# Transposes of a hybrid decoder block by DMA transfers on ScalarE's queue instead of TensorE

### What does this kernel compute?

```python
h = rms_norm(x, g_pre)
u, v, z_a, q, f, inp, z_b, a_a, a_b = split(h @ w_in)      # nine blocks of 1024 columns
y_a = (spatial_gating(gelu(u), gelu(v)) * silu(z_a)) @ w_branch_a
forget = lb + (1 - lb) * sigmoid(f)                        # k = 1 - forget, decay = cumulated log(forget)
o = rms_norm(hgrn2_chunked(silu(q) * 128 ** -0.5, k, log(forget), inp))   # state carried along the sequence
y_b = (o * silu(z_b)) @ w_branch_b
x1 = x + rms_norm((sigmoid(a_a) * y_a + sigmoid(a_b) * y_b) @ w_out, g_post)
x  = x1 + rms_norm((p @ w_ple) * sigmoid(x1 @ w_ple_gate + b), g_ple)
```

### What does the change do?

From the second tile on, the h, key and output transposes are DMA transfers that ScalarE issues (`dma_start_transpose`), each 128 x 1024 bf16 from SBUF to SBUF; those of x1 are so in all tiles. TensorE's transposes and the copies out of PSUM remain for h, keys and outputs of the first tile. The consumers wait for the DMA's semaphore in place of the copy's. KF's free layout goes from (j, c, t) to (c, j, t) while it holds keys, so that the keys of one chunk lie together; the first key operation of a tile therefore waits for all eight merges of the tile before. The gain of the outputs is multiplied in place in SBUF after the transfer.

```diff
-    KF4 = KF[:, :, :].rearrange("p j (c t) -> p j c t", c=NB)
+    KF4 = KF[:, :, :].rearrange("p a b -> p (a b)").rearrange("p (c j t) -> p j c t", c=NB, j=8)
...
-            wait_evac(("KT", g, c))
+            if g == 0:
+                wait_evac(("KT", g, c))
+            else:
+                pe.wait_ge(d_kT[c % 2], 16 * (2 * (g - 1) + c // 2 + 1))
...
-                    wait_evac(("hT", g, tb))
+                    if g == 0:
+                        wait_evac(("hT", g, tb))
+                    else:
+                        pe.wait_ge(d_hT[tb], 16 * g)
...
-                        if old and half == 0 and tb == 1:
-                            tr_x1(g - 1, 0)
-                        if old and half == 0 and tb == 3:
-                            tr_x1(g - 1, 1)
-                        if old and half == 1 and tb == 2:
-                            tr_x1(g - 1, 2)
...
-                    wait_evac(("x1T", g - 1, tb))
+                    pe.wait_ge(d_xT[tb], 16 * g)
...
+        def turn_h(g, tb):
+            if tb == 0:
+                full(("AB", g - 1, 7))
+            act.wait_ge(s_hn, 4 * g + tb + 1)
+            act.dma_start_transpose(out=hT[:, :, tb * 128:(tb + 1) * 128],
+                                    in_=hx[tb % 2][:, :]).then_inc(d_hT[tb], 16)
+
+        def turn_x1(g, tb):
+            if tb == 0:
+                full(("sp", g, 7))
+            act.wait_ge(s_x1b, 4 * g + tb + 1)
+            act.dma_start_transpose(out=x1T[:, :, tb * 128:(tb + 1) * 128],
+                                    in_=hx[tb % 2][:, :]).then_inc(d_xT[tb], 16)
+
+        def turn_k(g, c):
+            if c >= 2:
+                full(("kv", g, c - 2, 1))
+            else:
+                full(("kv", g - 1, c + 2, 1))
+            act.dma_start_transpose(out=KTr[c % 2][:, :].rearrange("p (a b) -> p a b", a=8),
+                                    in_=KF[:, 2 * c:2 * c + 2, :]).then_inc(d_kT[c % 2], 16)
+
+        def turn_o(g, c):
+            act.wait_ge(s_on, 4 * g + c + 1)
+            act.dma_start_transpose(out=obT[:, :, c * 128:(c + 1) * 128],
+                                    in_=szb[:, c, :]).then_inc(d_oT[c % 2], 16)
...
             if tb >= 2:                                    # x1_cast
-                b, n = fill[("x1T", g, tb - 2)]
-                act.wait_ge(s_full[b], n)
+                act.wait_ge(d_xT[tb - 2], 16 * (g + 1))
+            elif g + 1 < NT:
+                act.wait_ge(d_hT[tb + 2], 16 * (g + 1))
...
                 x1_cast(g - 1, 0)
+                turn_x1(g - 1, 0)
             if new:
                 decays(g, 0)
                 ev_inp(g, 0)
                 ev_inp(g, 1)
                 if old:
-                    ev_x1(g - 1, 0)
                     x1_cast(g - 1, 1)
+                    turn_x1(g - 1, 1)
...
                 if j == 0:                                 # Q
                     act.wait_ge(s_KF, 4 * g + 4)
+                if j == 0 and g > 0:
+                    turn_k(g, 0)
+                    turn_k(g, 1)
...
             if nxt:
                 for tb in range(NB):
-                    ev_h(g + 1, tb)
+                    turn_h(g + 1, tb)
...
+            if k >= 6:                                     # h_norm
+                dve.wait_ge(d_hT[(k - 2) % 4], 16 * ((k - 2) // 4))
+            if tb < 2 and g >= 2:
+                dve.wait_ge(d_xT[tb + 2], 16 * (g - 1))
...
+                dve.wait_ge(d_oT[c % 2], 16 * (2 * (g - 1) + c // 2 + 1))    # scale_o, g > 0
+                dve.tensor_tensor(out=oc, in0=oc, in1=gain, op=ALU.mult).then_inc(s_ob, 1)
...
-                    if g > 0:
-                        dve.wait_ge(s_mg, 8 * (g - 1) + j + 1)
+                    if g > 0 and j == 0:
+                        dve.wait_ge(s_mg, 8 * g)
```

More of the change, by code:

```diff
@@ L160, in build @@
     d_y = [sem("d_y%d" % tb) for tb in range(NB)]
+    d_hT = [sem("d_hT%d" % i) for i in range(NB)]
+    d_xT = [sem("d_xT%d" % i) for i in range(NB)]
+    d_kT = [sem("d_kT%d" % i) for i in range(2)]
+    d_oT = [sem("d_oT%d" % i) for i in range(2)]
     d_p, d_k, d_s, d_a, d_c, d_g = sem("d_p"), sem("d_k"), sem("d_s"), sem("d_a"), sem("d_c"), sem("d_g")
@@ L167, in build @@
                          "vn", "sv", "yap", "eg2")]
-    s_xe, s_xr, s_lne, s_lnr, s_oe, s_or, s_woe, s_wor, s_x1, s_wge, s_wgr, s_y, s_mg, s_on = [
-        sem(n) for n in ("xe", "xr", "lne", "lnr", "oe", "or", "woe", "wor", "x1", "wge", "wgr", "y", "mg", "on")]
+    s_xe, s_xr, s_lne, s_lnr, s_oe, s_or, s_woe, s_wor, s_x1, s_wge, s_wgr, s_y, s_mg, s_on, s_ob = [
+        sem(n) for n in ("xe", "xr", "lne", "lnr", "oe", "or", "woe", "wor", "x1", "wge", "wgr", "y", "mg", "on", "ob")]
     def two(b):
@@ L274, in transposes, with tr_k, tr_o @@
             m.then_inc(s_full[b], 1)
[L276 to L290, removed]
+        def tr_k(c):
+            pe.wait_ge(s_KF, 4)
+            transposes(("KT", 0, c), [KF4[:, j, c, :] for j in range(8)])
+        def tr_o(c):
+            pe.wait_ge(s_on, c + 1)
+            transposes(("obT", 0, c), [szb[:, c, j * 128:(j + 1) * 128] for j in range(8)])
         def scores(g, c):
@@ L345, in _ @@
         for tb in range(NB):
-            tr_h(0, tb)
+            pe.wait_ge(s_hn, tb + 1)
+            transposes(("hT", 0, tb), [hx[tb % 2][:, kc * 128:(kc + 1) * 128] for kc in range(8)])
         for g in range(NT + 1):
@@ L399, in _ @@
                         m.then_inc(s_full[b], 1)
-                    if tb == 0:
-                        tr_x1(g - 1, 3)
                 wdone[i0] = fill[("WG", g - 1, 3, 0)]
@@ L410, in _ @@
                         wdone[i] = fill[("ZB", g, tb, half)]
-                        if half == 0 and tb == 1:
-                            tr_k(g, 0)
+                        if g == 0 and half == 0 and tb == 1:
+                            tr_k(0)
                         if half == 0 and tb == 3:
@@ L420, in during_za @@
                         outputs(g, 0)
-                    if n == 1:
-                        tr_k(g, 1)
+                    if g == 0 and n == 1:
+                        tr_k(1)
                     if n == 3:
@@ L431, in during_u @@
                         outputs(g, 1)
-                    if n == 1:
-                        tr_k(g, 2)
+                    if g == 0 and n == 1:
+                        tr_k(2)
+                    if g == 0 and n == 4:
+                        tr_o(0)
                     if n == 3:
                         scores(g, 2)
-                    if n == 4:
-                        tr_o(g, 0)
                     if n == 5:
@@ L446, in _ @@
                         outputs(g, 2)
-                    if tb == 2:
-                        tr_o(g, 1)
+                    if g == 0 and tb == 0:
+                        tr_k(3)
+                    if g == 0 and tb == 2:
+                        tr_o(1)
                     token_major_half("V", g, hT, 1, tb, w1)
-                    if tb == 0:
-                        tr_k(g, 3)
                     if tb == 1:
@@ L461, in during_aa @@
                         outputs(g, 3)
-                    if n == 4:
-                        tr_o(g, 2)
+                    if g == 0 and n == 4:
+                        tr_o(2)
                 feature_major("AA", g, hT, during_aa)
                 def during_ab(n):
+                    if g == 0 and n == 5:
+                        tr_o(3)
                     if n < 4:
@@ L469, in during_ab @@
                         spatial(g, 2 * n + 1)
-                    if n == 5:
-                        tr_o(g, 3)
                 feature_major("AB", g, hT, during_ab)
-                def during_wa(n):
-                    if nxt and n in (1, 4, 7):
-                        tr_h(g + 1, n // 3)
                 pe.wait_ge(s_yap, 4 * g + 4)
[L478 to L485, removed]
+                feature_major("WA", g, gz)
+                if g == 0:
+                    for c in range(NB):
+                        wait_evac(("obT", g, c))
+                else:
+                    pe.wait_ge(s_ob, 4 * g)
+                feature_major("WB", g, obT)
     @block.scalar
@@ L505, in x_square, with ev_h, ev_k @@
                            accum_out=st_x(g, 0)[:, tb:tb + 1]).then_inc(s_xsq, 1)
-        def ev_h(g, tb):
-            b = full(("hT", g, tb))
+        def ev_h(tb):
+            b = full(("hT", 0, tb))
             act.copy(out=hT[:, :, tb * 128:(tb + 1) * 128],
                      in_=TB(b).rearrange("p (a b) -> p a b", a=8)).then_inc(s_evac[b], 1)
[L512 to L518, removed]
-            act.copy(out=KTr[c % 2][:, :], in_=TB(b)).then_inc(s_evac[b], 1)
+        def ev_k(c):
+            b = full(("KT", 0, c))
+            act.copy(out=KTr[c % 2][:, :], in_=TB(b)).then_inc(s_evac[b], 1)
+        def turn_h(g, tb):
[13 more added lines that the diff above has]
+                full(("kv", g, c - 2, 1))
+            else:
+                full(("kv", g - 1, c + 2, 1))
```

(72 more changed lines are left out.)

### What did one profiled run look like?

How to read it: one execution, slowest core, us unless ns; L and a number is a source line. 1 busy time by engine, 2 the same in 40 slices (tenths; PEclk the granted TensorE clock), 3 DMA queues, 4 the chain that set the end, 5 groups by cost and what they waited for, 6 DMA issues and landing times.

```text
span 3362.8 us, 58448 instructions; the slowest of 8 cores (3348.0 to 3362.8 us)
## 1 busy us (share of the span) xinstructions
PE 3285.7 (98%) x18785; PEld 1597.4 (48%) x18785; DVE 1747.0 (52%) x2812; ACT 1743.5 (52%) x3597; POOL 704.2 (21%) x797
## 2 busy tenths in 40 slices
PE   7899999999999999999999999999999999999997
PEld 3444444545444454544545444454544545444453
DVE  3434454555545565554655545565554655545553
ACT  5425446365553645546365553655546465553642
POOL 0112122221221212122121222212121121222213
PEclk9878999999999999999999999999999999999998
DMA  9995976345354544545345453543545345453431
GB/s 201 194 195 137 233 198 203 129 149 177 138 179 151 172 145 138 180 150 179 138 136 187 145 179 139 171 149 136 191 139 191 129 139 188 146 183 136 162 133 75
DMA packets 86437, 541.45 MB, mean 161 GB/s; under 512 B 10112, under 2 KB 10368, under 8 KB 29568
## 3 DMA queue, kind: packets, MB, share of 16 engines
q1 hardware_dynamic: 78048, 492.10, 42.7%
q0 software_dynamic: 8096, 45.62, 8.7%
HBM read 522.48 MB, written 60.82 MB: 173 GB/s over the span
## 4 chain that ended last, share of the span: by engine, by line
PE 90%; DMA 7%; POOL 1%; issue 1%; DVE 1%; ACT 0%; SPq 0%; POOLq 0%; ACTq 0%; DVEq 0%
PE ps_PB L254 49%; PE ps_PB L264 31%; DMA s_wslot<-wblk 4%; PE ps_PB L273 3%; PE ps_PB L397 2%; DMA wsc<-s_wslot 1%; PE ps_PB L393 1%; DMA s_wslot<-wsc 1%; PE ps_PB L340 1%; PE ps_PB L330 1%; PE ps_PB L314 1%; PE ps_PB L332 1%; DMA y<-s_X 0%; DMA s_X<-x 0%; POOL s_X L1121 0%
## 5 line engine op out<-in xcount | busy, mean ns | idle before, releaser
L254 PE MATMUL ps_PB<-s_hT,s_wslot 128*128 128x512 bf16 x6144 | 1391.4, 382 | 5.4 <-DMA s_wslot<-wsc 3.2
L254 PEld LDWEIGHTS ps_PB<-s_hT,s_wslot 128*128 128x128 bf16 x6144 | 592.4, 98 | 679.6 <-issue 39.1
L264 PE MATMUL ps_PB<-s_wslot,s_hT 128*128 128x512 bf16 x3072 | 707.5, 382 | 14.3 <-DMA s_wslot<-wblk 11.8
L264 PEld LDWEIGHTS ps_PB<-s_wslot,s_hT 128*128 128x128 bf16 x3072 | 294.2, 98 | 342.0 <-issue 33.1
L825 DVE TENSOR_TENSOR s_Am<-ps_PB,s_trim 128x512 bf16<-128x512 f32 x128 | 82.5, 686 | 405.7 <-PE ps_PB L301 405.7
L1045 POOL TENSOR_TENSOR s_stat<-s_stat,s_neghalf 128x1 f32<-128x1 f32 (+2 forms) x272 | 271.8, 999 | 44.7 <-POOL s_stat L1086 13.3
L264 PE MATMUL ps_PB<-s_wslot,s_vx 128*128 128x512 bf16 x1024 | 245.7, 383 | 4.2 <-DMA s_wslot<-wblk 4.2
L264 PE MATMUL ps_PB<-s_wslot,s_gz 128*128 128x512 bf16 x1024 | 230.3, 387 | 10.6 <-DMA s_wslot<-wblk 7.8
L614 ACT ACTIVATE s_A<-ps_PB 128x512 f32<-128x512 f32 x128 | 76.4, 597 | 302.4 <-PE ps_PB L254 302.4
L254 PE MATMUL ps_PB<-s_gz,s_wslot 128*128 128x512 bf16 x1024 | 231.5, 383 | 0.0
L254 PE MATMUL ps_PB<-s_A,s_wslot 128*128 128x512 bf16 x1024 | 229.1, 383 | 0.0
(11 more groups left out here) (104 smaller groups left out, 4259.6 us busy)
## 6 DMA issues: line engine op xcount, KB each, us to landing
s_wslot<-wsc SPq DMA_DIRECT2D x377, 1024.0 KB, 5.9
s_wslot<-wblk POOLq DMA_DIRECT2D x39, 1024.0 KB, 16.4
s_X<-x SPq DMA_DIRECT2D x64, 512.0 KB, 10.0
y<-s_X SPq DMA_DIRECT2D x64, 512.0 KB, 11.7
wsc<-s_wslot SPq DMA_DIRECT2D x26, 1024.0 KB, 14.3
s_pT<-p POOLq DMA_DIRECT2D x16, 256.0 KB, 5.5
s_gpre_b<-gpre_b SPq DMA_DIRECT2D x1, 512.0 KB, 16.0
s_gpost_b<-gpost_b SPq DMA_DIRECT2D x1, 512.0 KB, 23.4
```

What stands on the lines that cost most here:

```text
L254: m = pe.matmul(PB[b][:, :], w[:, kc, cb * 128:(cb + 1) * 128], rhs[:, kc, :], start=kc == 0, stop=kc == 7)
L264: m = pe.matmul(PB[b][:, :], lhs[:, kc, tb * 128:(tb + 1) * 128], w[:, kc, :], start=kc == 0, stop=stop and kc == 7)
```

### What were the times without the change?

| | |
|---|---|
| time, median of 3 runs | 3360.37 us |
| the profiled execution: time / span of its slowest core | 3364.34 / 3362.8 us |
| spans of the 8 cores | 3348.0 to 3362.8 us |
| TensorE busy | 3285.7 us, 98% of the span |
| VectorE, ScalarE, GpSimd busy | 52%, 52%, 21% |
| granted TensorE clock, by core | 0.984 to 0.991 |
| chain of waits that ended last | PE 90%, DMA 7%, all else 3% |
| DMA: SyncE's hardware queue | 492.10 MB, 42.7% of 16 engines' span |
| DMA: GpSimd's software queue | 45.62 MB, 8.7% |

### Faster or slower?

Change in run time: +1.2%.

| | before | after |
|---|---|---|
| time, undisturbed executions | 3358.43 to 3362.97 us | 3389.72 to 3408.01 us |
| ratio, 95% interval | | 1.0117, 1.0071 to 1.0162 |
| spans of the 8 cores in one execution | 3348.0 to 3362.8 us | 3329.5 to 3406.5 us (the one of 3408.01 us) |
| TensorE matmul instructions on a core | 18785 | 16833 |

The change makes the kernel 1.2% slower, where 2.7% faster was forecast. (In some executions, of either kernel, one die ran at a lower granted clock; they are left out of the ratio, and rows of after are those of core 3, on the undisturbed die of the profiled execution, span 3365.0 us.)

What follows compares the result with a forecast made beforehand. The prediction took TensorE to bound the kernel: 3360 - 109 (transposes leaving its stream) + 10 (last tile) gives 3261 us, and some late weights or evacuations make it 3268 us, with a range of 3245 to 3450.

Steps and rivals of the forecast that it cites:

- TensorE bounds the kernel, and a group of eight transposes is worth 0.445 us of its stream: TensorE's stream in all tiles: busy 98% of the span; removing 244 groups at 0.445 us saves 109 us.
- 64 MB beside 538 MB, an eighth more for DMA engines that are half idle; a transfer lands in 5 to 7 us, as a copy of its size, so all is hidden: DMA queues: 244 transfers of 256 KB land in 5 to 7 us, before their consumers ask, except in the last tile.
- the tightest place that the prediction named, x1 on ScalarE: ScalarE's order: the third x1 cast waits for the first x1 transfer, with about 8 us of other work between.
- the slack of the keys: Key transfers in a tile: over 20 us to land before they are needed.
- An eighth more: DMA engines: 64 MB of transposes beside the 538 MB of the two large queues adds about an eighth.
- The last tile loses 10 us by round trips: Last tile, with no projections to hide behind: the round trips of x1 cost some 10 us.
- The way to the other side: a transfer of 16.4 us stops ScalarE at the x1 casts: Third and fourth x1 casts: ScalarE stands 8 us at each, 16 us in 16 tiles, about 3510 us; slower: chance 0.23.

### Why was the prediction wrong: the transfers were priced at an average load of the DMA engines?

The main cause: in the first two tiles and at the start of the third, casting loads and stores of the weights fill the DMA engines (0.98 and 0.77 busy in the first two tiles of the kernel before); beside them a transposing transfer lands after 8 to 28 us (median by array, second tile) instead of 3 to 7, TensorE and the engines that feed it wait for it, and on core 3 of the profiled execution these three tiles lose 94 us (8.2 + 73.0 + 12.6) against the slowest core before; the later ones gain 92. The slowest of the eight cores, which sets the time, loses 1.2%. With TensorE's transposes kept in the first three tiles, and DMA transposes only from the fourth on, the kernel took 0.976 of the time before. With loads and stores of this kind repeated in the seventh tile of that kernel, the tile took 279 us on one core, where the same traffic beside TensorE's transposes left it at 224.

- *TensorE bounds the kernel, and a group of eight transposes is worth 0.445 us of its stream.* Right, to the digit: 16 groups a tile are 7.1 us, and a tile of the steady part went from 202.5 to 195.4 us. Reading a group's worth from the distance between starts, and not from the 0.61 us of its duration, was what made it so.
- *64 MB beside 538 MB, an eighth more for DMA engines that are half idle; a transfer lands in 5 to 7 us, as a copy of its size, so all is hidden.* This is the step that failed. Half idle was the mean of the execution; the slices of the page before showed 5 to 9 tenths in the first seven, four of them 9. Beside that traffic the tightest place that the prediction named, x1 on ScalarE, gave way earlier than at the third cast: issuing the second x1 transfer behind the first held ScalarE for 31.4 us, and TensorE stood 32.7 us at WG. Outside those tiles the medians are 3 to 7 us, and the step holds on that core: one transfer of keys in most tiles takes 15 to 20 us, and the slack of the keys hides it.
- *An eighth more.* Also mis-sized: by engine time it is a quarter more (14.0 over 43.6 + 9.1). The transposes' queue takes 14.0% of the engines' span for 63.99 MB, against 43.6% for 492.10 MB on SyncE's queue: 2.5 times the engine time for each byte (14.0 / 63.99 over 43.6 / 492.10). The DMA share of a steady tile rose from 0.47 to 0.65. The Trainium skill, "Advanced Engine Details and Errata", X-Bar Transpose (TRN2), has transposing DMAs as fast as regular ones. By the engine time of these packets the trace does not agree.
- *The last tile loses 10 us by round trips.* It lost nothing: from the last WO to the end 59.3 us after, 60.4 before.
- *The way to the other side: a transfer of 16.4 us stops ScalarE at the x1 casts.* A mechanism of that kind came, in three tiles instead of sixteen, and with 73 us in the worst instead of 16. Two waits of VectorE, in program order ahead of work that TensorE needs, were not seen: the gain of the outputs ahead of the add to the carried state, which cost TensorE 27.8 us in one wait of the second tile, and the normalisation of h ahead of the merge of WA, 25.8 us in the first.

What ended the largest waits is the landing: x1's first transfer landed at 319.95 us and TensorE went on at 320.19, an output's at 455.59 and VectorE went on at 456.04, h's first at 230.51 and VectorE went on at 230.62. How much the holding of ScalarE's sequencer adds stays open; issuing the transfers from another queue was not tried. With the DMA transposes from the fourth tile on, stalls of 8 to 22 us remain in scattered tiles. On the slowest core they come from late transfers of the outputs (VectorE waits 74.0 us for them in four tiles, TensorE 48.1 us behind it), without any casting traffic; why these land late is not shown. Since the slowest of eight cores sets the time, they cost more than their mean (3245 to 3286 us over the cores of one such execution).

### What carries over to other kernels?

Price a transfer by the load of the DMA engines in the stretch where it runs, read from the page's slices, and never by the mean of the execution: here a saving of 7.1 us a tile was real, and the start-up traffic of the first tiles took all of it back. Where work moves from an engine to DMA, start it after the one-time traffic: that alone is the difference between 1.012 and 0.976 here, though some transfers still landed after up to 28 us at ordinary traffic. A wait for a transfer inside an in-order stream (the gain of the outputs and the normalisation of h on VectorE, the issue on ScalarE) delays everything behind it, so it deserves the same question as a wait of TensorE.

### What did the runs show of the hardware?

A DMA transpose of 128 x 1024 bf16 is cut into 1056 packets (257664 over 244), mean 248 bytes, or 66 for each of the 16 engines if they are shared evenly; a 1 MB load moves in packets of 8 KB. The Trainium skill, "DMA: Bandwidth & Descriptors", Queues, rings and completion order, says that an engine takes turns between its queues packet by packet. An estimate by that rule: if each small packet waited for one casting packet (mean 0.673 us in the second tile before), 66 of them would take 44 us. The median of x1 in the second tile after, 27.5 us, lies below that, and the longest two took 44.4 and 49.7 us. Whether the trace's small packets are the packets of that rule is not shown. But turns are not all. Durations of single packets, from the trace (late start is the kernel with DMA transposes from the fourth tile on):

```
                                                  casting loads (us)       SyncE's queue (us)
stretch                                           mean   max   over 3 us   mean   max   over 3 us
before, 2nd tile (TensorE transposes)             0.673   2.7      0       0.315   2.2      0
after, 2nd tile                                   0.761  17.8     28       0.350   7.5     45
seventh tile cast again, TensorE transposes       0.682   2.8      0       0.296   2.4      0
seventh tile cast again, DMA transposes           0.700   9.4     16       0.342  10.7     42
before, 5th and 6th tile                          none                     0.300   3.4      1
after, 5th and 6th tile                           none                     0.311   7.8     20
late start, slowest core, 4th and 5th tile        none                     0.339   8.2     62
```
At 277 us of the kernel after, 2 us behind the first x1 transfer, single 8 KB casting packets sat on the engines for some 14 us, and all queues together moved 42 and 17 GB/s in the two stretches of 7.6 us from 273 us on. So transposes and ordinary traffic delay each other, in both directions and most beside casting traffic; how is not shown. Issuing a transpose is not free for ScalarE: 1.2 to 2.1 us in the fifth tile, 31.4 us behind a transfer that has not landed.
